# Layer 0 of a hybrid trunk: x is transposed without its norm, and the norm's weights and roots are put in behind

## What was changed

In layer 0, x is flipped as it lands. The norm's weight, now a column per chunk of 128 features, is multiplied in when ScalarE and VectorE split the flipped chunks, one instruction per chunk of 128 columns where one per bank of 512 stood. The root of each token is multiplied in behind the products: into the rotary angles' cosines and sines (a copy, trig0), into the gate and the value of the convolution (a row of roots, spread over the partitions by TensorE from a diagonal), into one half of the stick-breaking operands by the same row, into the scale of its scores, and into the copies of both values. The squares of x and their roots move behind the squares of the memory. The first weight group is asked for between the halves of the first x tile, the constants are loaded by ScalarE's queue, and the passes of the first four groups run in another order: all passes of groups 0 and 1 first, for both token tiles. The diff, cut (new semaphores and the places of the new buffers left out):

```diff
+        def by_half(a):
+            return a.rearrange("p (c n) -> p c n", c=2)
...
-            for n in range(2):
+            def first_rows(n):
                 sp_.dma_start(h[:, n * NT:(n + 1) * NT], x[0:P, n * NT:(n + 1) * NT]).then_inc(x0_in[n].sem, 16)
-            sp_.dma_start(cst[:, 0:CC_TRI], consts[:, 0:CC_TRI]).then_inc(head_in.sem, 16)
+
+            first_rows(0)
             group(0)
+            first_rows(1)
             group(1)
             x_rows(1)
             group(2)
...
-            before_sub_layer(0, 0, 0)
             pool.dma_start(posi[:, :], pos).then_inc(pos_in.sem, 16)
-            before_sub_layer(0, 0, 1)
             for l in range(DEPTH):
                 pool.dma_start(mem_gains[l * KC:(l + 1) * KC, :],
                                gains[l, MEM_G, :].rearrange("(k n) -> k n", k=KC)).then_inc(mem_gains_in.sem, 16)
             for t in range(TOK):
                 pool.wait_ge(mem_ms.sem, mem_ms.at(0, t - TOK + 1))
                 rsqrt(S_MRS + t, S_MMS + t).then_inc(mem_rs.sem, 1)
+            for t in range(TOK):
+                before_sub_layer(0, 0, t)
             load_params(0)
...
-                pool.wait_ge(xn_ready.sem, xn_ready.at(l, 2 * TOK))
+                if l:
+                    pool.wait_ge(xn_ready.sem, xn_ready.at(l, 2 * TOK))
+                else:
+                    pool.wait_ge(root_row_in.sem, 1)
+                    pool.wait_ge(gpad_in.sem, 1)
+                    pool.wait_ge(k_roped.sem, TOK)
+                    pool.wait_ge(sbT_in.sem, 2)
                 gain(gpre, gpre_in, l, X_PRE)
...
             def squares_x(t):
+                act.wait_ge(mem_sq.sem, mem_sq.at(0, t + 1 - TOK))
                 for n in range(2):
                     act.wait_ge((x1_in if t else x0_in[n]).sem, 16)
                     cols = slice(t * D + n * NT, t * D + (n + 1) * NT)
                     act.activation(junk[:, cols], h[:, cols], ACT.Square, accum_out=st(S_HSQ + 2 * t + n)).then_inc(h_sq.sem, 1)
 
             def squares_memory(t, landed):
-                act.wait_ge(h_sq.sem, h_sq.at(0, 2 * TOK))
                 act.wait_ge(landed.sem, 16)
                 act.activation(junk[:, t * D:(t + 1) * D], memn[:, t * D:(t + 1) * D], ACT.Square,
                                accum_out=st(S_YSQ + t)).then_inc(mem_sq.sem, 1)
 
-            def first_input_hi(t, b):
-                act.wait_ge(xt_tr.sem, 2 * t + b + 1)
-                act.activation(x_chunks(0, b, t), blocks(psCD[b]), ACT.Copy).then_inc(xt_hi.sem, 1)
-
-            act.wait_ge(gain0_room.sem, 1)
-            act.dma_start(gain0[0:2, :], gains[0, MIX_PRE, :].rearrange("(n c) -> n c", n=2)).then_inc(gain0_in.sem, 16)
+            def first_input_hi(t, b, n=4):
+                act.wait_ge(gain0_cols.sem, 1)
+                act.wait_ge(x0_tr.sem, 1)
+                if t or b:
+                    act.wait_ge(xt_tr.sem, 2 * t + b + 1)
+                for c in range(n):
+                    e = act.activation(x_chunks(0, b, t)[:, c], first_block(t, b, c), ACT.Copy,
+                                       scale=gain0[:, 4 * b + c:4 * b + c + 1])
+                e.then_inc(xt_hi.sem, 1)
+
+            act.dma_start(cst[:, 0:CC_TRI], consts[:, 0:CC_TRI]).then_inc(head_in.sem, 16)
+            act.dma_start(gain_rows, gains[0, MIX_PRE, :].rearrange("(k p) -> k p", p=P)).then_inc(gain0_in.sem, 16)
             act.wait_ge(half_set.sem, 1)
             own.link(act.activation(junk[:, 0:1], st(S_POW), ACT.Sin))
-            squares_x(0)
+            first_input_hi(0, 0, 2)
             split_group(0, 0)
-            for b in range(2):
-                first_input_hi(0, b)
             split_group(0, 1)
-            squares_x(1)
+            first_input_hi(0, 1)
+            first_input_hi(1, 0)
             split_group(0, 2)
             split_group(0, 3)
-            for b in range(2):
-                first_input_hi(1, b)
+            first_input_hi(1, 1)
...
                 else:
                     for t, landed in enumerate((mem0_in, mem1_in)):
                         squares_memory(t, landed)
-                    split(g_cv + PER_TILE - 1)
+                        split(g_cv + t)
+                    for t in range(TOK):
+                        squares_x(t)
+                        split(g_cv + 2 + t)
...
-                act.activation(sig, accs[1][1][:, :], ACT.Sigmoid).then_inc(cv_sig.sem, 1)
+                if l:
+                    act.activation(sig, accs[1][1][:, :], ACT.Sigmoid).then_inc(cv_sig.sem, 1)
+                else:
+                    act.wait_ge(gate_scaled.sem, 1)
+                    act.activation(sig, sig, ACT.Sigmoid).then_inc(cv_sig.sem, 1)
...
-                    act.activation(dlv[:, t * NT:(t + 1) * NT], accs[1][t][:, :], ACT.Copy).then_inc(dlv_in.sem, 1)
+                    if not l:
+                        act.wait_ge(h_rs.sem, t + 1)
+                    act.activation(dlv[:, t * NT:(t + 1) * NT], accs[1][t][:, :], ACT.Copy,
+                                   scale=1.0 if l else st(S_HRS + t)).then_inc(dlv_in.sem, 1)
...
+                if l:
+                    transposed_in(sbT.rearrange("p c n -> p (c n)"), [a[:, :] for a in accs[0]], G_SBQK + PER_TILE, sbT_in)
+                else:
+                    act.wait_ge(w_used.sem, w_used.at(l, G_SBQK + PER_TILE))
+                    act.activation(sbT[:, 2:4], by_half(accs[0][1][:, :]), ACT.Copy).then_inc(sbT_in.sem, 1)
...
-                act.activation(sbv, accs[1][0][:, :], ACT.Copy).then_inc(sbv_in.sem, 1)
+                for t in range(TOK):
+                    rows_t = slice(t * SB_W, (t + 1) * SB_W)
+                    e = act.activation(sbv[:, rows_t], accs[1][0][:, rows_t], ACT.Copy, scale=1.0 if l else st(S_HRS + t))
+                e.then_inc(sbv_in.sem, 1)
...
-            dve.memset(gain0, 0.0).then_inc(gain0_room.sem, 1)
-            own.link(dve.memset(pick, 0.0))
-            own.link(dve.memset(pick[0:2, P:2 * P], 1.0))
-            dve.memset(pick[0:1, P:2 * P], 0.0)
-            dve.memset(pick[0:1, 0:P], 1.0).then_inc(spread_set.sem, 1)
+            dve.memset(ones0, 1.0).then_inc(ones_set.sem, 1)
...
-            def first_scale(t, n):
-                cols = slice(t * D + n * NT, t * D + (n + 1) * NT)
-                dve.wait_ge(gain0_spread.sem, n + 1)
-                dve.wait_ge(h_rs.sem, t + 1)
-                dve.scalar_tensor_tensor(xn[:, cols], h[:, cols], st(S_HRS + t),
-                                         psAB[n], ALU.mult, ALU.mult).then_inc(xn_ready.sem, 1)
+            def first_input_rest():
+                dve.wait_ge(xt_tr.sem, 1)
+                for c in range(2, 4):
+                    e = dve.tensor_scalar(x_chunks(0, 0, 0)[:, c], first_block(0, 0, c), gain0[:, c:c + 1], None,
+                                          ALU.mult)
+                e.then_inc(x0_hi_rest.sem, 1)
+                dve.wait_ge(x0_hi_rest.sem, 1)
 
             def first_input_lo(t, b):
                 dve.wait_ge(xt_hi.sem, 2 * t + b + 1)
-                dve.tensor_tensor(x_chunks(1, b, t), blocks(psCD[b]), x_chunks(0, b, t).bitcast(F32),
-                                  ALU.subtract).then_inc(xt_lo.sem, 1)
-
-            norm_input(0, 0, 0)
-            for n in range(2):
-                first_scale(0, n)
+                for c in range(4):
+                    e = dve.scalar_tensor_tensor(x_chunks(1, b, t)[:, c], first_block(t, b, c),
+                                                 gain0[:, 4 * b + c:4 * b + c + 1],
+                                                 x_chunks(0, b, t)[:, c].bitcast(F32), ALU.mult, ALU.subtract)
+                e.then_inc(xt_lo.sem, 1)
+
+            def roots_diagonal(t):
+                dve.wait_ge(head_in.sem, 16)
+                dve.wait_ge(h_rs.sem, t + 1)
+                dve.tensor_scalar(diag[:, t * P:(t + 1) * P], ident, st(S_HRS + t), None,
+                                  ALU.mult).then_inc(diag_set.sem, 1)
+
+            def first_angles_scaled():
+                dve.wait_ge(trig_ready.sem, 1)
+                for t in range(TOK):
+                    cols = slice(2 * t * HALF, 2 * (t + 1) * HALF)
+                    own.link(dve.tensor_scalar(trig0[:, cols], trig[:, cols], st(S_HRS + t), None, ALU.mult))
+
+            dve.wait_ge(gain0_tr.sem, 1)
+            dve.tensor_copy(gain0, psAB[0][:, 0:KC]).then_inc(gain0_cols.sem, 1)
+            dve.wait_ge(gain0_cols.sem, 1)
+            first_input_rest()
+            first_input_lo(0, 0)
             split_group(0, 0)
-            first_input_lo(0, 0)
             split_group(0, 1)
-            norm_input(0, 0, 1)
             first_input_lo(0, 1)
-            for n in range(2):
-                first_scale(1, n)
+            first_input_lo(1, 0)
             split_group(0, 2)
             split_group(0, 3)
-            for b in range(2):
-                first_input_lo(1, b)
+            first_input_lo(1, 1)
...
```

(141 more changed lines are left out.)

## What the kernel has to compute

```python
def rms_norm(x, g):
    xf = x.astype(jnp.float32)
    y = xf * lax.rsqrt(jnp.mean(xf * xf, axis=-1, keepdims=True) + EPS)
    return (y * g.astype(jnp.float32)).astype(x.dtype)
...
def hybrid_mixer(h, positions, w_in, ...):
    u = h @ w_in
    o1 = 3 * SB_WIDTH
    o2 = o1 + 2 * CV_WIDTH
    sb = u[..., :o1].reshape(b_, s_, 3, SB_HEADS, HEAD_DIM)
    cv = u[..., o1:o2]
    dl = u[..., o2:].reshape(b_, s_, 3, DL_HEADS, HEAD_DIM)
    a_out = stick_breaking_attention(sb[:, :, 0], sb[:, :, 1], sb[:, :, 2]).reshape(b_, s_, SB_WIDTH)
    b_out = conformer_conv(cv[..., :CV_WIDTH], cv[..., CV_WIDTH:], ...)   # val * sigmoid(gate), a conv of 31 taps, ...
    q = rope(dl[:, :, 0], positions)
    k = rope(dl[:, :, 1], positions)
    c_out = dilated_mixture(q, k, dl[:, :, 2]).reshape(b_, s_, DL_WIDTH)
    return jnp.concatenate([a_out, b_out, c_out], axis=-1) @ w_out
...
    for l in range(DEPTH):
        y = hybrid_mixer(rms_norm(h, mix_norm_pre[l]), positions, w_in[l], ...)
        h = h + rms_norm(y, mix_norm_post[l])
```

## The kernel as it stood

| what | value |
|---|---|
| time, median of 3 (range) | 818.95 us (818.94 to 819.08) |
| profiled execution, time / span | 818.96 us / 816.8 us |
| granted TensorE clock, mean | 0.999 of full speed |
| PE, busy | 808.3 us (99%), 4636 matmuls |
| DVE, busy | 654.4 us (80%) |
| ACT, busy | 528.0 us (65%) |
| POOL, busy | 29.3 us (4%) |
| chain of work that ended last | PE 90%, DVE 5%, ACT 3%, issue 1% |
| bytes moved in the first two slices of 20.4 us | 304 and 280 GB/s |

### Its profile

How to read it: one execution, slowest core, us unless ns; L and a number is a source line. 1 busy time by engine, 2 the same in 40 slices (tenths; PEclk the granted TensorE clock), 3 DMA queues, 4 the chain that set the end, 5 groups by cost and what they waited for, 6 DMA issues and landing times.

```text
span 816.8 us, 12147 instructions
## 1 busy us (share of the span) xinstructions
PE 808.3 (99%) x4636; PEld 697.9 (85%) x4636; DVE 654.4 (80%) x1149; ACT 528.0 (65%) x823; POOL 29.3 (4%) x54
## 2 busy tenths in 40 slices
PE   8999999999999999999999999999999999999997
PEld 5998888889888888888899889888988888888885
DVE  6899996777776899997387999948788489999753
ACT  6656886568557777765365589656766477776441
POOL 2100000010010000000010000001000000000000
PEclk9999999999999999999999999999999999999999
DMA  8755345472564566556567443456635545655651
GB/s 304 280 183 179 104 129 169 142 261 98 161 246 138 156 205 203 182 186 218 192 202 237 148 155 106 136 173 204 208 111 198 182 130 181 199 178 190 226 186 52
DMA packets 40446, 145.72 MB, mean 178 GB/s; under 512 B 4594, under 2 KB 4738, under 8 KB 40388
## 3 DMA queue, kind: packets, MB, share of 16 engines
q1 hardware_dynamic: 38448, 138.38, 52.1%
q0 software_dynamic: 1936, 6.55, 2.4%
q10 hardware_dynamic: 4, 0.00, 0.0%
HBM read 143.87 MB, written 1.05 MB: 177 GB/s over the span
## 4 chain that ended last, share of the span: by engine, by line
PE 90%; DVE 5%; ACT 3%; issue 1%; DMA 0%; DVEq 0%; POOLq 0%; POOL 0%; ACTq 0%
PE acc L1686 8%; PE psCD L1686 4%; PE acc L1652 4%; PE acc L1654 4%; PE acc L1653 4%; PE acc L1696 4%; PE acc L1749 4%; PE psAB L1686 4%; PE acc L1751 4%; PE acc L1750 4%; PE psAB L1654 3%; PE psAB L1652 3%; PE psAB L1653 3%; PE psCD L1599 3%; PE acc L1669 3%; PE acc L1670 2%
## 5 line engine op out<-in xcount | busy, mean ns | idle before, releaser
L996 DVE TENSOR_TENSOR wlo<-raw,whi 128x1024 fp32r<-128x1024 f32 x240 | 288.0, 1221 | 68.3 <-ACT whi L569 66.7
L569 ACT ACTIVATE whi<-raw 128x1024 fp32r<-128x1024 f32 x240 | 249.4, 1057 | 121.1 <-PE acc L1654 44.1
L1686 PE MATMUL acc<-xT,whi 128*128 128x512 f32 x288 | 89.0, 390 | 0.0
L1686 PEld LDWEIGHTS acc<-xT,whi 128*128 128x128 f32 x288 | 54.1, 188 | 11.8
L1540 DVE SCALAR_TENSOR_TENSOR KT<-V,par,KT 128x255 f32<-128x255 f32 (+1 forms) x144 | 59.9, 479 | 2.1 <-ACT KT L929 1.5
L1696 PE MATMUL acc<-xT,wlo 128*128 128x256 f32 x288 | 58.0, 283 | 0.0
L1669 PE MATMUL acc<-xT,whi 128*128 128x256 f32 x176 | 50.9, 289 | 0.0
L1276 DVE SCALAR_TENSOR_TENSOR arena<-arena,par 128x256 f32<-128x256 f32 x120 | 50.2, 479 | 0.8 <-ACT arena L769 0.8
L1686 PE MATMUL psCD<-xT,whi 128*128 128x512 f32 x160 | 50.0, 393 | 0.0
L1670 PE MATMUL acc<-xT,whi 128*128 128x256 f32 x176 | 49.7, 283 | 0.0
L1671 PE MATMUL acc<-xT,wlo 128*128 128x256 f32 x176 | 49.7, 282 | 0.0
(11 more groups left out here) (336 smaller groups left out, 2083.7 us busy)
## 6 DMA issues: line engine op xcount, KB each, us to landing
raw<-stream_dram SPq DMA_DIRECT2D x256, 512.0 KB, 4.1
gpost<-gain_dram POOLq DMA_DIRECT2D x6, 512.0 KB, 5.2
gpre<-gain_dram POOLq DMA_DIRECT2D x5, 512.0 KB, 5.8
memn<-mem_dram SPq DMA_DIRECT2D x2, 512.0 KB, 10.1
out_dram<-h SPq DMA_DIRECT2D x4, 256.0 KB, 2.0
cst<-const_dram SPq DMA_DIRECT2D x1, 896.0 KB, 6.3
h<-x_dram SPq DMA_DIRECT2D x2, 256.0 KB, 2.8
h<-x_dram SPq DMA_DIRECT2D x1, 512.0 KB, 7.7
```

Source lines behind the costliest of these rows:

```text
L569: act.activation(home(g)[0], raw[:, s * GW:(s + 1) * GW], ACT.Copy).then_inc(w_hi.sem, 1)
L996: dve.tensor_tensor(lo, raw[:, cols], hi.bitcast(F32), ALU.subtract).then_inc(w_lo.sem, 1)
L1686: e = pe.matmul(up_halves(j, c), whi[:, cols], both, start=k == 0, stop=k == KC - 1)
```

## Expected

Past the opening, VectorE's in-order list up to the rotated keys was to bound TensorE: perhaps 2 us gained, 2.8 us paid and partly hidden, then a 0.69 us pass and split scores, net gain 0.4 us: 818.5 us, range 816.3 to 821.0.

## Timing with the edit

Change in run time: +0.17%.

| what | before | after |
|---|---|---|
| time, median (range) of 22 runs each | 818.89 us (818.53 to 819.72) | 820.34 us (819.63 to 820.81) |
| ratio to before, 95% interval | | 1.0017 (1.0011 to 1.0022) |
| profiled execution, time / span | 818.96 / 816.8 us | 819.90 / 817.8 us |
| VectorE / ScalarE, busy | 654.4 / 528.0 us | 656.8 / 530.6 us |
| chain that ended last: PE, DVE, ACT | 90%, 5%, 3% | 79%, 13%, 5% |

The kernel became 1.45 us slower. The profiled execution of after is one of its quicker ones, 0.94 us above that of before. These lines of the page of after answer to the table of before: the engines' busy times, and the shares of the chain that ended last.

The account below looks back on a forecast made before the run.

Parts of the forecast that it names:

- a small gain: Whole kernel: a net gain of 0.4 us, to 818.5 us; chance of faster by over 0.2% 0.34.
- The opening: First products on TensorE: first product at about 8.2 us, little waiting, gate's products 2 to 3 us sooner.
- The keys as the place where TensorE loses its lead: Flip of the rotated keys: VectorE is only 0.8 us ahead, so TensorE's lead is mostly lost in waiting.
- the sum: VectorE gains perhaps 2 us, pays 2.8 us partly hidden, then a 0.69 us pass and split scores: net gain 0.4 us.
- VectorE gains perhaps 2 us at the start: Opening: splits of weight groups 4 to 7 come sooner, but less than TensorE's products, as ScalarE's squares of x stand between.
- pays 2.8 us: VectorE ahead of the keys' flip: two gate passes about 0.69 us each, roots' copy 0.42, angles, diagonals and splits perhaps 1.
- its few idle gaps: VectorE's list: idle gaps hide some of the 2.8 us of added work; no size given.
- one more pass of 0.69 us and split scores follow: Behind the rotated keys: one more pass of 0.69 us and split scores; no size given for the scores.
- the sigmoid now waits for the first of these passes: Gate: the sigmoid waits for the first of VectorE's two added 128x512 passes of about 0.69 us; the wait was given no size.
- The forecast's worst case, 821.0 us: VectorE hides nothing and gains nothing at its start: keys 2.8 us later against a 0.8 us lead; slower by over 0.2%: 0.27.
- the lead of 0.8 us: Keys: VectorE rotates them until 65.19 us, TensorE flips them at 66.02 us, so VectorE is 0.8 us ahead.

Follow-up runs that it names:

- four further kernels: The change with late roots left out (819.74 us), sigmoid's table loaded ahead (818.86), both edits (818.40), or all but the opening's roots left out (817.14); before: 818.93.

## Review

### Why the forecast of a small gain was wrong

**The main cause.** In the kernel before, TensorE and VectorE came through the first mixer side by side (the keys were rotated at 65.19 us and flipped at 66.02 us), VectorE by one fixed list nearly without gaps. The change starts TensorE sooner, and from the opening to the last conv taps at 124 us VectorE's list and ScalarE's replies to it then set the time. The quicker opening, with the roots (the norm's factor of each token) left out at the gate, in the rotary angles and in the stick-breaking operands and scores, took 817.14 us against 818.93: 1.79 us won. The rest of the change costs 3.20 us on that list (820.34 against 817.14). The largest piece is a table load: ScalarE's sigmoid waits for a gate that VectorE scales first, its table load of 1.28 us stands behind that wait, and VectorE waits for the sigmoid. With the load moved ahead, and nothing else, the kernel took 818.86 us in place of 820.34. The passes for the stick-breaking roots cost another 0.5 to 0.6 us (818.40 against 818.86 us, 819.74 against 820.34). The gate's two passes and the scaled angles, less what they hide of the wait for the sigmoid, cost 1.26 us (818.40 against 817.14). In this order 1.48, 0.46 and 1.26 make the 3.20.

**The opening: right in kind, and under-told.** The first product was forecast at 8.2 us and came at 7.00; the gate's products were forecast 2 to 3 us sooner and came 2.58 us sooner. The forecast that VectorE would gain less than TensorE, since ScalarE now has the squares of x between its splits of weights, held too: 2.28 us at the angles in the profiled execution. That execution had a lucky opening. In the profiles of four further kernels, whose opening is the same code, ScalarE's rotary angles start at 36.42 to 36.78 us against 35.97 in the profile of the change, 0.45 to 0.81 us later, and the gate's products come only 1.77 to 2.13 us sooner than before. So the median probably gains some 1.7 us at the angles, which would account for the gap between the 0.94 us of the profiled executions and the 1.45 us of the medians.

**The keys as the place where TensorE loses its lead: right.** The forecast set VectorE's rotated keys at 65.19 us against TensorE's flip at 66.02 and said that the lead would mostly be lost in waiting for them. They came at 65.19 us again, TensorE waited for them, and behind their flip 0.99 of its 2.58 us were left. The keys are not the only such place: with the table load moved ahead TensorE no longer waits for them, and waits for VectorE's rotary softmaxes (0.21 and 0.39 us) and conv taps (0.85 us) instead.

**The step that failed: the sum.** It held "VectorE gains perhaps 2 us at the start and pays 2.8 us, of which its few idle gaps hide some" and "one more pass of 0.69 us and split scores follow", and came to a net gain of 0.4 us. On VectorE's list these terms are 2 less 2.8 less 0.69, a loss of 1.5 us; for a gain of 0.4 us the gaps would have had to hide 1.9 us. They hid 0.4 us, two waits of VectorE around the gate that shrank (0.34 us to nothing, 0.26 to 0.19). The rest was not there: between 40 and 120 us the list before waits 0.60 us at most at any one place, each time for an answer of ScalarE. Nor could TensorE make the loss good, since it waits for VectorE's last conv taps at 123.22 us already in the kernel before (0.26 us). One term was not priced: "the sigmoid now waits for the first of these passes" was told without the table load, whose 1.28 us stood in the trace before at 38.58 us, beside VectorE's work. It made VectorE's wait for the sigmoid 0.97 us longer (1.51 us against 0.54).

That 1.5 us lies so near the measured 1.45 is luck. The 2.8 us had the row of roots and the diagonals in it, which VectorE works off ahead of the angles and still has them 2.28 us sooner, and it lacked the longer wait. The forecast's worst case, 821.0 us, has the 2.8 us less the lead of 0.8 us, but not the late pass of 0.69 us that the same sum names.

The Trainium skill (ScalarE: Activation LUTs, "What ACT_TABLE_LOAD costs") gives a switch of tables as a load of about 1283 ns and a drain of about 1380 ns. The trace agrees with the load (1.28 us) and shows no drain: in the kernel before an activation ends at 38.57 us, the load starts at 38.58 us, and the sigmoid follows at 39.88 us, 0.02 us behind the load's end. By that section a switch would cost an estimated 1.4 us more than it did here.

**What stays open.** The whole of 3.20 us and the 1.48 us of the table load are clear of the noise; the split of the rest is less sure. With the passes for the stick-breaking roots left out alone, the interval of the ratio to the kernel before (0.9999 to 1.0017) overlaps that of the change (1.0011 to 1.0022). That they cost something rests on the traces: TensorE's wait for the last conv taps fell from 0.86 to 0.22 us without them, and from 0.85 to 0.22 us where the table load was moved too. The intervals behind the 1.26 us touch as well (0.9982 to 1.0000 and 0.9964 to 0.9985), though every run of the one kernel (817.72 us and up) lies above every run of the other (up to 817.43 us). What makes the opening differ by up to 0.8 us from one profile to the next was not tried.

### What to carry to other kernels

Where a second engine works through one fixed list nearly without gaps, a few us won by TensorE ahead of it are not yet won: add up what the change puts on that list up to the next place where TensorE waits for it, and take no credit for gaps that are themselves waits for answers. A norm put in behind a product is not saved but moved, here from four passes in the opening to several ahead of and behind the keys. When an activation gets a new wait ahead of it, look for a table load between the two; one tiny activation of the same function ahead of the wait lets it run beside other work.

### What the runs showed of the hardware

In the change the sigmoid's table load ran only behind the wait that stands ahead of the sigmoid: it began at 37.95 us, 0.07 us after the pass that wrote the scaled gate had ended, with ScalarE idle for the 1.68 us before. With one small sigmoid placed ahead of the wait, the load ran at 36.78 us, right behind the activation of the rotary angles. One pass of 128x768 cut into 512 and 256 columns cost 1.06 us of the chain where the whole had cost 0.88, 0.18 us more; the two also read their factor from a tile where the one had a constant, and no run tells these apart.
